# Rows of x from group 2 on loaded by GpSimd's DMA queue in place of SyncE's

### Which function is being tuned?

```python
def _layer(h, ln_mix, w_in, lb, hg_norm, sinks, w_out, ln_mlp, w_up, w_down, S0, ck=None, cv=None):
    xn = _rmsnorm(h, ln_mix)
    zq, zf, zi, zg, sq, sk, sv = _split(xn @ w_in)
    o_hg, S_new = _hgrn2(zq, zf, zi, zg, lb, hg_norm, S0)     # linear attention, chunkwise
...
    o_swa = _swa_prompt(q, k, v, sinks)                       # window of 128 keys
...
    h = h + jnp.concatenate([o_hg, o_swa], axis=-1) @ w_out
    u = _rmsnorm(h, ln_mlp) @ w_up
    h = h + jnp.square(jax.nn.relu(u)) @ w_down
```

### Which lines change?

The staged and residual rows of the groups from 2 on, and the residual rows of group 1, are loaded by GpSimd's queue, at the same places of the list and behind the same waits, with semaphores of their own (xp_in). SyncE keeps the staged rows of groups 0 and 1, the residual of group 0, the new tokens' rows, and everything else. The four staged loads of group 2 come in GpSimd's program after its mask constants.

```diff
--- before.py
+++ after.py
@@ -504,6 +504,7 @@
     lnmix_in, lnmlp_in, gfin_in = sig("lnmix_in"), sig("lnmlp_in"), sig("gfin_in")
     small_in, spf_ok = sig("small_in"), sig("spf_ok")
     x_in = [sig("x_in%d" % i) for i in range(9)]
+    xp_in = [sig("xp_in%d" % i) for i in range(8)]
     y_out = [sig("y_out%d" % i) for i in range(9)]
     w_in = [sig("w_in%d" % i) for i in range(6)]
     c_in = [[sig("c_in%d_%d" % (i, p)) for p in range(2)] for i in range(8)]
@@ -513,6 +514,16 @@
     ss_out = [sig("ss_out%d" % i) for i in range(NS0)]
     kv_out, kvc_out, sp_out = sig("kv_out"), sig("kvc_out"), sig("sp_out")
     outputs = y_out + ss_out + [kv_out, kvc_out, sp_out]
+
+    def staged(g, j):
+
+        i = sslot(g, j)
+        return (xp_in if 2 <= g < SMP else x_in)[i](("s", g, j))
+
+    def residual(g, j):
+
+        i = xslot(g, j)
+        return x_in[8](("s", SMP, 0)) if g == SMP else (xp_in if g else x_in)[i](("r", g, j))
 
     def dense_evicted(s):
         return act_dense(s) if s[0] in ACT_EVICTS else dve_dense(s)
@@ -851,7 +862,7 @@
             k, g = s[0], s[1]
             B, TB, nt = buf(g), width(g), tiles_of(g)
             if k == "n1":
-                norm_stats(s, xres[sslot(g, s[2])], x_in[sslot(g, s[2])](("s", g, s[2])))
+                norm_stats(s, xres[sslot(g, s[2])], staged(g, s[2]))
             elif k == "n2":
                 i = 8 if g == SMP else xslot(g, s[2])
                 e.wait_ge(*dve_dense(("out", g, s[2], 1)))
@@ -1226,7 +1237,7 @@
                 stt(out=t1, in0=OB, scalar=hgn[:, 0:1], in1=rstd, op0=ALU.mult, op1=ALU.mult).then_inc(*t1_ok.tick((g, j)))
             elif k == "out":
                 i = xslot(g, s[2])
-                e.wait_ge(*(x_in[8](("s", SMP, 0)) if g == SMP else x_in[i](("r", g, s[2]))))
+                e.wait_ge(*residual(g, s[2]))
                 e.wait_ge(*pe_dense(s))
                 c = slice(s[3] * 512, (s[3] + 1) * 512)
                 tt(out=xres[i][:, c], in0=dbank(s), in1=xres[i][:, c], op=ALU.add).then_inc(*dve_dense.tick(s))
@@ -1363,6 +1374,26 @@
             build(mnt, "mnt", ([[-8, 16], [-1, 8]], 0, 1, GE, 0.0), ([[8, 16], [0, 8]], 7, -1, GE, 0.0))
             build(rsel, "rsel", ([[0, 16], [-1, 8]], 0, 1, ALU.not_equal, 1.0), value=0.0)
 
+        def stage_x(g, j):
+            i = sslot(g, j)
+            if g >= 3:
+                e.wait_ge(*y_out[i]((g - 3, j)))
+            else:
+                e.wait_ge(*pe_dense(("out", 0, G - 1, 1)))
+                e.wait_ge(*w_out[6]((0, WO)))
+                e.wait_ge(*w_out[7]((0, WO + 1)))
+            n = g * G + j
+            p.dma_start(out=xres[i], in_=x_d[n * 128:(n + 1) * 128, :]).then_inc(*xp_in[i].tick(("s", g, j), 16))
+
+        def residual_x(g, j):
+            i = xslot(g, j)
+            if g + 1 < NG:
+                e.wait_ge(*dve_normed(("n1", g + 1, j)))
+            else:
+                e.wait_ge(*y_out[i]((g - 2, j)))
+            n = g * G + j
+            p.dma_start(out=xres[i], in_=x_d[n * 128:(n + 1) * 128, :]).then_inc(*xp_in[i].tick(("r", g, j), 16))
+
         def state_rows(q):
 
             e.wait_ge(*s0_in[q % NS0](q))
@@ -1384,6 +1415,12 @@
             if s == ("up", 0, 0):
                 sample_constants()
                 new_masks()
+                for j in range(G):
+                    stage_x(2, j)
+            if k == "xs":
+                stage_x(g, s[2])
+            elif k == "xr":
+                residual_x(g, s[2])
             if k == "h2" and g != SMP:
                 j = s[2]
                 e.wait_ge(*st_ok((g, j)))
@@ -1430,25 +1467,12 @@
         e = Eng(nc.sync)
         dma = nc.sync.dma_start
 
-        def stage_x(g, j):
-            i = sslot(g, j)
-            if g >= 3:
-                e.wait_ge(*y_out[i]((g - 3, j)))
-            elif g == 2:
-                e.wait_ge(*pe_dense(("out", 0, G - 1, 1)))
-                e.wait_ge(*w_out[6]((0, WO)))
-                e.wait_ge(*w_out[7]((0, WO + 1)))
+        def first_x(kind, g, j):
+            i = (sslot if kind == "s" else xslot)(g, j)
+            if kind == "r":
+                e.wait_ge(*dve_normed(("n1", g + 1, j)))
             n = g * G + j
-            dma(out=xres[i], in_=x_d[n * 128:(n + 1) * 128, :]).then_inc(*x_in[i].tick(("s", g, j), 16))
-
-        def residual_x(g, j):
-            i = xslot(g, j)
-            if g + 1 < NG:
-                e.wait_ge(*dve_normed(("n1", g + 1, j)))
-            else:
-                e.wait_ge(*y_out[i]((g - 2, j)))
-            n = g * G + j
-            dma(out=xres[i], in_=x_d[n * 128:(n + 1) * 128, :]).then_inc(*x_in[i].tick(("r", g, j), 16))
+            dma(out=xres[i], in_=x_d[n * 128:(n + 1) * 128, :]).then_inc(*x_in[i].tick((kind, g, j), 16))
 
         def load_w(u):
             cid, sl = u[1], slot_of[u]
@@ -1470,12 +1494,12 @@
             dma(out=wbf_d[cid][:, 0:n], in_=wring[sl][:, 0:n]).then_inc(*w_out[sl].tick(u, 16))
 
         for j in range(G):
-            stage_x(0, j)
+            first_x("s", 0, j)
         dma(out=lnmix, in_=lnmix_d).then_inc(*lnmix_in.tick("in", 16))
         for t, d_ in ((lbl, lbl_d), (hgn, hgn_d), (sink, sink_d)):
             dma(out=t, in_=d_).then_inc(*small_in.tick("all", 16))
         for j in range(G):
-            stage_x(1, j)
+            first_x("s", 1, j)
         for s in order:
             k, g = s[0], s[1]
             for u in loads_at.get(s, ()):
@@ -1484,17 +1508,11 @@
             for u in stores_at.get(s, ()):
                 store_w(u)
             if k == "n1T" and g == 1:
-                residual_x(0, s[2])
+                first_x("r", 0, s[2])
             if s == ("n1T", 1, 0):
                 dma(out=lnmlp, in_=lnmlp_d).then_inc(*lnmlp_in.tick("in", 16))
             elif s == ("up", 0, 0):
                 dma(out=gfin, in_=gfin_d).then_inc(*gfin_in.tick("in", 16))
-                for j in range(G):
-                    stage_x(2, j)
-            elif k == "xs":
-                stage_x(g, s[2])
-            elif k == "xr":
-                residual_x(g, s[2])
             elif k == "finb":
                 i = xslot(g, s[2])
                 e.wait_ge(*fin_ok(("fina",) + s[1:]))
```

### What did one profiled run look like?

One profiled execution on the slowest core, in us unless ns is written; L12 is line 12 of the kernel. 1 busy time (PEld: TensorE's weight loads), 2 busy tenths in 40 slices (PEclk: granted clock), 3 DMA queues, 4 the chain that ended last, 5 costly groups with the idle time before them and its releaser, 6 DMA issues.

```text
span 1736.3 us, 28697 instructions; the slowest of 8 cores (1719.5 to 1736.3 us)
## 1 busy us (share of the span) xinstructions
PE 1556.6 (90%) x9301; PEld 765.2 (44%) x9301; DVE 864.0 (50%) x1894; ACT 697.6 (40%) x1263; POOL 148.5 (9%) x200
## 2 busy tenths in 40 slices
PE   5658699998899989998799998999899999888998
PEld 2234244444444444444344444444444454444553
DVE  3553476335562565435563366526563377365223
ACT  3745642444243542534224442435334452513122
POOL 2002111100110000000000000000000010141000
PEclk9879799999999999999799999999999999999999
DMA  9925588799758663347444472346434482986321
GB/s 202 239 70 96 182 146 166 154 220 231 203 143 197 215 220 114 124 165 221 151 146 142 150 243 110 126 154 218 165 127 158 139 268 80 241 252 216 142 97 61
DMA packets 73455, 290.61 MB, mean 167 GB/s; under 512 B 10944, under 2 KB 28352, under 8 KB 50496
## 3 DMA queue, kind: packets, MB, share of 16 engines
q1 hardware_dynamic: 59872, 254.70, 44.6%
q0 software_dynamic: 13440, 34.08, 13.3%
HBM read 276.18 MB, written 48.63 MB: 187 GB/s over the span
## 4 chain that ended last, share of the span: by engine, by line
PE 75%; DMA 9%; ACT 6%; issue 5%; DVE 4%; DVEq 0%; ACTq 0%; POOL 0%; SPq 0%; POOLq 0%
PE pb L609 33%; PE pb L764 25%; DMA XR<-x 8%; PE pb L751 5%; PE pb L617 4%; ACT s_junk L833 1%; PE pb L630 1%; PE pb L663 1%; PE pb L671 1%; PE pb L641 1%; DMA wr<-wall 1%; DMA wr<-wbf 1%; ACT s_P L971 1%; ACT s_rl L982 1%; DMA sg<-st 1%
## 5 line engine op out<-in xcount | busy, mean ns | idle before, releaser
L609 PE MATMUL pb<-s_hnT,wr 128*128 128x512 bf16 x2048 | 485.5, 387 | 18.0 <-DVE XR L1232 12.6
L764 PE MATMUL pb<-wr,aT 128*128 128x512 bf16 x2112 | 484.3, 384 | 0.8 <-issue 0.2
L764 PEld LDWEIGHTS pb<-wr,aT 128*128 128x128 bf16 x2112 | 205.1, 99 | 244.1 <-issue 17.5
L982 ACT ACTIVATE s_rl<-pb 128x512 bf16<-128x512 f32 (+1 forms) x288 | 160.6, 561 | 363.1 <-PE pb L609 357.2
L609 PEld LDWEIGHTS pb<-s_hnT,wr 128*128 128x128 bf16 x2048 | 195.5, 99 | 244.6 <-issue 42.3
L609 PE MATMUL pb<-xnT,wr 128*128 128x512 bf16 (+1 forms) x1152 | 258.1, 372 | 3.8 <-DMA wr<-wall 2.2
L1245 DVE TENSOR_TENSOR aT<-s_rl 128x512 bf16<-128x512 bf16 (+1 forms) x288 | 124.4, 434 | 263.9 <-ACT s_rl L982 262.9
L1254 DVE SCALAR_TENSOR_TENSOR XR<-pb,s_hrs,XR 128x512 f32<-128x512 f32 x132 | 99.0, 750 | 276.6 <-PE pb L764 276.5
L609 PEld LDWEIGHTS pb<-xnT,wr 128*128 128x128 bf16 x1152 | 109.5, 100 | 130.2 <-issue 19.1
L833 ACT ACTIVATE s_junk<-XR 128x1024 bf16<-128x1024 f32 x99 | 104.2, 1053 | 89.0 <-DVE XR L1254 34.7
L751 PE MATMUL pb<-wr,s_omT 128*128 128x512 bf16 x464 | 108.3, 388 | 3.8 <-POOL s_omT L1405 2.0
(11 more groups left out here) (188 smaller groups left out, 1546.0 us busy)
## 6 DMA issues: line engine op xcount, KB each, us to landing
wr<-wbf SPq DMA_DIRECT2D x155, 1024.0 KB, 7.1
XR<-x SPq DMA_DIRECT2D x64, 512.0 KB, 9.5
wr<-wall POOLq DMA_DIRECT2D x58, 512.0 KB, 11.9
wbf<-wr SPq DMA_DIRECT2D x21, 1024.0 KB, 12.1
y<-XR SPq DMA_DIRECT2D x32, 512.0 KB, 9.9
wr<-wbf SPq DMA_DIRECT2D x7, 512.0 KB, 7.7
sg<-st SPq DMA_DIRECT2D x9, 256.0 KB, 8.6
ss<-sg SPq DMA_DIRECT2D x9, 256.0 KB, 3.3
```

The costliest lines, as they stand in the source:

```text
L609: ins = mm(bk[:, 0:TB], lhsT=W[:, h, k, :], rhs=src[:, k, :], start=k == 0, stop=k == 7)
L764: ins = mm(bk, lhsT=aT(g)[:, fl, j * 128:(j + 1) * 128], rhs=W[:, f, :], start=fl == 0, stop=fl == 15)
L982: act(out=r[:, 0:TB], in_=dbank(s)[:, 0:TB], func=AF.Relu).then_inc(*act_dense.tick(s))
```

### What were the times without the change?

| | |
|---|---|
| time, median of 3 runs | 1733.43 us (1731.93 to 1734.88) |
| profiled execution, its time and its span | 1737.36 us, span 1736.3 us |
| busy: TensorE, VectorE, ScalarE, GpSimd | 90%, 50%, 40%, 9% |
| chain that ended last | PE 75%, DMA 9% (of it XR<-x 8%), ACT 6%, DVE 4% |
| issue to landing, median: XR<-x (SyncE, 512 KB, x64) | 9.5 us |
| wr<-wbf (SyncE, 1024 KB, x155); y<-XR (SyncE, 512 KB, x32) | 7.1 us; 9.9 us |
| wr<-wall (GpSimd, 512 KB, casting, x58) | 11.9 us |

### What did the forecast say?

The prediction took TensorE, busy 90% of the span, as the bound. It set 6 to 12 us saved once against 0 to 4 us lost on residual loads: about 6 us less, 1727 us, range 1714 to 1742.

### Did it help?

Change in run time: +0.48%.

The changed kernel takes 1742.21 us (median of 5 executions), the kernel before 1733.43 us (5). The ratio is 1.0048, 95% interval 1.0032 to 1.0064: the change makes the kernel slower, by 8.8 us between the medians. In some executions, whatever the kernel, the cores of one die are granted a lower clock and take longer (here 1940.77 us after and 1758.23 us before, one each); they are left out of every ratio.

A forecast was written before the change was run, and what follows sets the result against it.

The forecast's parts named there:

- The residual loads would lose 0 to 4 us in all: First residual load of each group, on the chain: GpSimd writes descriptors, partly offset by no queueing behind weight loads; 0 to 4 us lost.
- half to one us a load: Each group's first residual load: estimated extra time for GpSimd to write the descriptors, half to one us more, six times.
- Freeing SyncE is worth nothing: SyncE's weight loads: TensorE hardly ever waits for weights, so freeing SyncE for them gains nothing.
- One stretch would save 6 to 12 us: Group with the cache copies: the first stage load, 28.06 us on the chain, passes the copies; 6 to 12 us saved, once.
- this wait for the gated output: Group with cache copies: GpSimd holds attention work until the last y store lands; output at about 825 us instead of 831.
- released by the same normed tile: Each group's first residual load: the normed tile releases it either way, so leaving SyncE's program gains nothing.
- The strongest way to the slower side: Six groups: GpSimd, blocked, delivers state copies and gated outputs late, residual loads 3 us later; 1745 us; chance of slower 0.22.

### Why was the prediction wrong?

It forecast 1727 us, about 6 us less; the kernel took 1742.21 us, 8.8 us more and just outside the range of 1714 to 1742.

**Main cause of the measured outcome.** In the stretch in which the MLP of group 1 runs (from VectorE's first scaling of the output rows y of group 0 to that of group 1), the residual load of group 2's first tile stands behind four casting weight loads in GpSimd's one queue. On core 3 it lands 18.9 us after its issue instead of 10.2 us, and TensorE stands at the matmul behind it for 16.1 us, where it stood 2.5 us (and 4.7 us at the normed tile ahead of it). Over the 8 cores the load also leaves 4.3 us after the normed tile that releases it instead of 0.1 us, because GpSimd's program issues the casting loads first, and the stretch takes 209.3 us instead of 200.5 us (medians). No other stretch moved by more than 0.8 us, so these 8.8 us account for the whole loss. Issuing the four casting loads right after the residual load, on the same queue, brings the stretch to 197.1 us and the kernel to 1726.63 us; putting this single load back on SyncE's queue brings the stretch to 198.3 us and the kernel to 1728.99 us (one execution).

Point by point:

- *The residual loads would lose 0 to 4 us in all, by descriptors written in software, partly won back because they no longer queue behind SyncE's weight loads.* This step failed. It looked only at the queue the loads left. The queue that they joined carries weight loads too: the 58 casting loads of groups 0 and 1, which the page shows. Nor did the cost that the step did count show, half to one us a load (a guess that no row supported): in the three stretches without casts or cache copies, from the normed tile to the start of the residual addition it takes 7.4, 7.1 and 7.3 us after, 7.8, 7.5 and 7.4 us before. The loss of a queue is not a small amount for each load but all of it at one load, and only in the group where casts still run.
- *Freeing SyncE is worth nothing.* True for TensorE's waits for weights, and yet it had an effect. SyncE no longer waits for y ahead of a weight store, so on core 3 the store leaves at 405.64 us and not at 419.47 us, and the second pair of casting loads that waits for it leaves at 426.10 us and not at 438.21 us, just ahead of the residual load. That costs nothing while the load is on SyncE's queue (the stretch takes 198.3 us with this load alone put back). But the order within GpSimd's program would have held the load in the other case too: with only the residual loads moved, store and casts were late again, the load left at 441.79 us, and the kernel took 1743.0 us, ratio 1.007, no less than with all loads moved.
- *One stretch would save 6 to 12 us, since the staged load no longer queues behind the cache copies.* The first half was right: the load that took 28 us landed in 4.5 us, and VectorE began the normed tile 33.4 us after the first output scaling instead of 44.4 us. But it did not pass the copies in a queue of its own, as forecast: it left before they were issued (4.8 us after the first output scaling, the copies at 9.6 us), since GpSimd's program reached it earlier than SyncE's had (16.1 us), and the next staged load, which did leave among the copies, took 17.4 us on the new queue. Nothing of the 11 us arrived, because GpSimd waits in order. The same program holds the staged loads that wait for y stores, which themselves still queue behind the cache copies on SyncE's queue. The prediction counted this wait for the gated output, but took its end from the kernel before, where the fourth staged load left 37.3 us after the first output scaling (median; 823 us on core 3). It ended at 42.6 us (831 us on core 0), and TensorE stood 5.9 to 10.8 us for the gated output, where it had stood 9.3 to 13.8 us for the normed tile. Why the y stores landed some 5 us later was not followed up. The prediction did not count GpSimd's wait for the residual load at all ("released by the same normed tile"): on core 0 that load stood ready at 823.9 us and left at 834.25 us. From normed tile to residual addition it took 21.5 us instead of 10.3 us, and the stretch 206.8 us instead of 206.2 us (medians). With the two waiting staged loads set behind the residual load, the stretch took 197.6 us, 8.6 us less than before the change and within the 6 to 12 us forecast, and the kernel 1733.32 us.
- *Would that saving have come with the residual loads left on SyncE?* No: with the staged loads alone moved, the stretch with the cache copies stayed at 206.9 us. On core 0 the residual load then left with the normed tile at 811.40 us and needed 19.4 us: both copies had landed by 809.71 us, but the new tokens' rows, two y stores and three weight loads that had queued behind them still stood ahead in SyncE's queue. The gated output was as late as with both moved, and TensorE stood 7.5 us for it.
- *The strongest way to the slower side: GpSimd late and each residual load 3 us later, 1745 us.* The side was right and the size near, 1742.21 us, by luck: the mechanism was another. The first gated output did come 4 to 9 us late in the stretch from group 0 to 1 (30.9 to 35.9 us after the first output scaling instead of 26.7 us), but TensorE waited for it there on one core of eight only, 1.5 us; and no loss of 3 us on every residual load showed, but one of some 10 us on a single load (from normed tile to residual addition 22.2 us instead of 11.9 us).

The DMA engines do serve the two queues side by side. On SyncE's queue the residual load landed in 10.9 us, while the two casting loads that left GpSimd's queue 1.2 and 0.6 us before it needed 10.7 and 15.7 us; behind four of them in their queue it needed 18.9 us. The Trainium skill, "DMA: Bandwidth & Descriptors", section "Queues, rings and completion order", says that each DMA engine takes turns between the queue rows that have work, and, of the rows that SyncE and ScalarE issue on, that an engine consumes the descriptors of a ring in order. Its section "SWDGE vs HWDGE vs iDMA" says that only one queue is allocated to the software path. The landing of 10.9 us agrees with the first; the 18.9 us fit one software queue served in order, too. The Trainium skill, "DMA: Bandwidth & Descriptors", section "Latency and other measured facts", gives the software path about 1 us to the first byte against 0.6 us; no such loss shows in the 7.1 to 7.4 us of the quiet stretches here.

Not tried: both mends at once (casting loads behind the residual load, and the waiting staged loads behind it). The 1.5 us by which the first output scaling starts later in the changed kernel's profiled execution do not seem to belong to the change: the kernel with the two staged loads set behind, which is the changed kernel up to there, has it 0.3 us later than before. How much of the loss is GpSimd's program and how much its queue was separated on core 3 only, where the moment of issue was the same.

### What carries over to other kernels?

A load moved to another queue takes on two lists of predecessors: the transfers ahead of it in that queue, and the waits ahead of it in that engine's program. Read both for each group or phase before pricing the move. The median landing time improved here from 9.5 to 7.2 us while the one load on the critical path went from 10.2 to 18.9 us. If a moved load lands sooner, ask whether its queue did it or an earlier issue: here one landed in 4.5 instead of 28 us because it left before the bulk. Keep loads that wait for something slow behind the work that is on the path, and keep a small, urgent load ahead of the bulk transfers of its queue, even if it is issued in the same microsecond.

### What did the runs show of the hardware?

A load of 512 KB from GpSimd's queue (software_dynamic in the profile) landed no later here than one from SyncE's (hardware_dynamic): GpSimd spent 0.53 to 0.60 us on the issue where SyncE mostly spent 0.33 us, and in quiet stretches the rows were there 7.1 to 7.4 us after the normed tile, against 7.4 to 7.8 us. Order in a queue decided the landing, on core 3: issued 1.2 us behind the last pair of four casting loads, 512 KB of rows landed after 18.9 us; issued 0.6 us ahead of the first of them, after 9.5 us. The exchange was not free for the bulk: with the rows ahead, the last two of the four casting loads landed 15.5 and 20.7 us after their issue, in the other order 15.6 and 18.2 us. TensorE hardly stood for it: in that stretch it waited for a casting load on one core of eight, 0.6 us.
